# A decoder step's selected-block attention: one semaphore per sample, scores sample by sample, issuing loops written out

## The edit

Each sample has its own two semaphores. The loops that issue the transfers are unrolled in Python, so block addresses in `IDX` and `KVG` are constants. TensorE waits for one sample's transfers, computes that sample's scores for both heads and both halves, and goes on to the next; the loop over halves is now the inner one. Transfers, matmul shapes and their number stay as they are.

```diff
-        blocks_in = sem("blocks_in")
-        pool_in = sem("pool_in")
+        blocks_in = [sem(f"blocks_in{b}") for b in range(NB)]
+        pool_in = [sem(f"pool_in{b}") for b in range(NB)]
...
             eng.wait_ge(idx_ready, 1)
-            with eng.Fori(0, NB) as b:
+            for b in range(NB):
                 for n in range(0, len(slots), 4):
                     some = slots[n:n + 4]
-                    rows = [eng.value_load(m.IDX[0:1, ds(b * (G * TOPK) + slot, 1)]) for slot in some]
+                    rows = [eng.value_load(m.IDX[0:1, b * (G * TOPK) + slot:b * (G * TOPK) + slot + 1]) for slot in some]
                     for slot, row in zip(some, rows):
                         g, s = divmod(slot, TOPK)
                         half = slice(s % 2 * DH, s % 2 * DH + DH)
-                        eng.dma_start(m.KVG[half, ds(b, 1), g, s // 2], d["slc"][ds(row, 1), g]
+                        eng.dma_start(m.KVG[half, b:b + 1, g, s // 2], d["slc"][ds(row, 1), g]
                                       .rearrange("n p c -> p n c"))\
-                            .then_inc(pool_in if eng is nc.gpsimd else blocks_in, 16)
+                            .then_inc((pool_in if eng is nc.gpsimd else blocks_in)[b], 16)
...
-            pe.wait_ge(blocks_in, 20 * NB * 16)
-            pe.wait_ge(pool_in, 10 * NB * 16)
             pe.wait_ge(idx_ready, 2)
-            for half in range(2):
-                rows = slice(half * DH, (half + 1) * DH)
-                for n in range(NBG16):
+            for n in range(NBG16):
+                if n % G == 0:
+                    pe.wait_ge(blocks_in[n // G], 20 * 16)
+                    pe.wait_ge(pool_in[n // G], 10 * 16)
+                for half in range(2):
+                    rows = slice(half * DH, (half + 1) * DH)
                     mm = pe.matmul(m.PS[0:ROWS, 2 + half, :].rearrange("p (a b) -> p a b", b=BLK),
                                    m.QM[rows, n * ROWS:(n + 1) * ROWS], m.KVG[rows, n // G, n % G, :, 0:BLK],
                                    start=(n == 0), stop=(n == NBG16 - 1))
```

## What the kernel has to compute

```python
_, idx = lax.top_k(score, ksel)
...
kg = ks[b][garr, ib]
vg = vs[b][garr, ib]
...
ss = jnp.einsum('qgrd,gqkld->grqkl', qb, kg).astype(jnp.float32) * scale - slopes[...] * dist[:, None]
pp = masked_softmax(ss, (dist >= 0)[:, None], (-2, -1))
return jnp.einsum('grqkl,gqkld->qgrd', pp, vg.astype(jnp.float32))
```

## The kernel as it stood

| what | us |
|---|---|
| median of three runs | 4134.35 |
| the profiled execution, its own time | 4125.61 |
| its span | 4124.0 |
| PE busy in the span | 3528.3 |
| DVE busy | 1357.1 |
| ACT busy | 1346.8 |
| POOL busy | 1491.5 |

### Profiler output for the unedited kernel

The page is one execution under the profiler, slowest core; times in us unless marked ns, Lnnn a source line. Parts: engine busy times, 40 slices in busy tenths (PEclk is TensorE's granted clock), DMA queues, the critical chain, the costliest instruction groups (busy, mean ns, idle before and its releaser), DMA issues. The chain is left out here.

```text
span 4124.0 us, 63868 instructions
## 1 busy us (share of the span) xinstructions
PE 3528.3 (86%) x22287; PEld 3308.2 (80%) x22287; DVE 1357.1 (33%) x2012; ACT 1346.8 (33%) x2200; POOL 1491.5 (36%) x964
## 2 busy tenths in 40 slices
PE   5988886996288887799999996888887799999997
PEld 5966665996067776799999996877776699999997
DVE  3034441002004445444333332044244444343332
ACT  2134441000013443344343442223323234343442
POOL 2300002442302222256666663122122146666663
PEclk9878886997579989899999998999899799999998
DMA  1400002883200001134444442100101124444443
GB/s 69 136 7 0 0 0 79 264 273 115 66 21 32 26 26 58 57 112 136 134 137 150 140 152 84 47 33 25 47 32 52 68 92 137 139 138 135 141 139 120
DMA packets 158154, 372.99 MB, mean 90 GB/s; under 512 B 22411, under 2 KB 78027, under 8 KB 156317
## 3 DMA queue, kind: packets, MB, share of 16 engines
q1 hardware_dynamic: 116828, 310.96, 23.5%
q10 hardware_dynamic: 29440, 32.78, 2.4%
q0 software_dynamic: 11776, 27.80, 2.0%
HBM read 352.76 MB, written 22.89 MB: 91 GB/s over the span
## 5 line engine op out<-in xcount | busy, mean ns | idle before, releaser
L493 POOL TENSOR_TENSOR back_WL<-back_RAW,back_WH 128x1024 fp32r<-128x1024 f32 (+1 forms) x408 | 956.1, 2349 | 681.1 <-ACT back_WH L594 680.5
L532 PE MATMUL PS<-back_TH,back_WH 128*128 128x344 f32 x2112 | 677.4, 321 | 14.6 <-DVE back_TL L703 14.6
L532 PE MATMUL PS<-back_TL,back_WH 128*128 128x344 f32 x2112 | 675.4, 320 | 0.0
L532 PE MATMUL PS<-back_TH,back_WL 128*128 128x344 f32 x2112 | 675.1, 320 | 0.0
L594 ACT ACTIVATE back_WH<-back_RAW 128x1024 fp32r<-128x1024 f32 (+1 forms) x408 | 421.6, 1034 | 523.8 <-DMA back_RAW<-in_w 363.2
L532 PEld LDWEIGHTS PS<-back_TH,back_WH 128*128 128x128 f32 x2112 | 398.4, 189 | 16.3 <-issue 12.1
L532 PEld LDWEIGHTS PS<-back_TL,back_WH 128*128 128x128 f32 x2112 | 398.4, 189 | 0.0
L532 PEld LDWEIGHTS PS<-back_TH,back_WL 128*128 128x128 f32 x2112 | 398.4, 189 | 0.0
L741 DVE TENSOR_TENSOR back_HL<-back_TMP,back_HH 128x344 f32 x132 | 322.6, 2444 | 128.4 <-ACT back_HH L607 128.4
L1066 PE MATMUL PS<-layer_XH,layer_WH 128*128 128x344 f32 x960 | 328.1, 342 | 29.3 <-POOL layer_WL L1016 28.2
L532 PE MATMUL PS<-back_HH,back_WH 128*128 128x344 f32 x1056 | 338.4, 320 | 0.0
(11 more groups left out here) (358 smaller groups left out, 6129.7 us busy)
## 6 DMA issues: line engine op xcount, KB each, us to landing
back_RAW<-in_w SPq DMA_DIRECT2D x360, 512.0 KB, 3.3
layer_AR<-in_cmp SPq DMA_DIRECT2D x192, 128.0 KB, 4.3
layer_AR<-in_cmp POOLq DMA_DIRECT2D x192, 128.0 KB, 4.2
back_RAW<-in_w SPq DMA_DIRECT2D x48, 384.0 KB, 3.1
layer_AR<-in_cmp ACTq DMA_DIRECT2D x128, 128.0 KB, 4.1
layer_WR<-in_w_even SPq DMA_DIRECT2D x54, 256.0 KB, 2.7
layer_WR<-in_w_odd SPq DMA_DIRECT2D x50, 256.0 KB, 2.8
XT<-in_xT SPq DMA_DIRECT2D x4, 1032.0 KB, 7.9
```

Source lines behind the costliest of these rows:

```text
L493: pool.tensor_tensor(lo, raw, hi.bitcast(F32), ALU.subtract).then_inc(wl_ready, 1)
L532: mm = pe.matmul(m.PS[:, bank, 0:CH], wgt[:, t % RING, w], tok[:, k0 + k], start=(k0 + k + n == 0), stop=(last and n == 2 and k == kt - 1))
```

## Expected

The prediction took transfers and then score matmuls, one behind the other ahead of VectorE's softmax step, to bound the changed stretch. From 4134.35 us it took 34 for hidden scores and 3 for unrolled loops: about 4097, range 4087 to 4107.

## Timing with the edit

Faster: a run takes 1.1% less time than it did.

The changed kernel took 4086.85 us in the median, the kernel before, run beside it, 4132.52 us. The ratio is 0.9887 with a 95% interval of 0.9858 to 0.9916: 35 to 59 us less, about 46 by the medians. The changed kernel's four executions took 4079.45, 4081.01, 4092.69 and, at a mean granted clock of 0.64, 6161.81 us, which the median counts and the ratio leaves out. The profiled execution of the changed kernel spans 4079.4 us, that of before 4124.0.

The account below looks back on a forecast made before the run.

Parts of the forecast that it names:

- Transfers and scores stood one behind the other on the path: Before the softmax step: transfers from 1017.0 to 1108.7 without matmuls, then score matmuls alone to 1149, both on the path.
- 33 to 37 us from this, 34 in the sum: Score matmuls: seven eighths move under the transfers, leaving one sample's 3.4 to 6.9 us where there were 40.3.
- so I count 3: Issuing of the transfers: unrolled loops drop register operations on the loop's index, counted as 3 us saved.
- The estimate of 4 to 7 us: Issuing stretch: saving from dropped register operations, 0.05 of 1.12 us per issue at the load, maybe as much at the transfer.
- Loading of longer code would cost some of it: Issuing queues: code loaded once instead of being repeated may give back some of the 4 to 7 us.
- the rival outcome: Issuing code outgrows sequencers: 0.5 us more for 80 issues, fetch 40 us longer, about 4140 us; slower by over 0.2%: 0.03.

## Review

### Why the prediction was wrong

Forecast was 4097 us, 37 under before, in a range of 4087 to 4107. Measured was 4086.85, 0.15 us under the range and about 46 under the kernel run beside it. The direction and the hiding of the scores held; the term for the written-out loops was mis-sized. The interval of the whole gain, 35 to 59 us, still holds 37, so the miss is read from the stretch of the change, from VectorE's writing of the block ids to its first softmax step: it shrank by 48.8 us, from 133.3 to 84.5.

- **Transfers and scores stood one behind the other on the path: right.** That was the reading of 91.7 us with no matmul and 40.3 us with no transfer. The softmax step's wait for the scores fell from 128.7 to 79.9 us, and the stages behind the stretch kept their length to 1.1 us in the profiled executions. The main cause of the gain is the score matmuls of seven samples, which now run under the transfers: behind the last landing 3.7 us are left where there were 39.6. With scores taken by pairs of samples and the hardware loops kept, the stretch lost 34.9 us.
- **33 to 37 us from this, 34 in the sum: right in size (35.9), not by the reason given, and inside the 33 to 37 by luck.** The forecast was 6.9 us for a sample's scores at half clock and 3.4 at full clock, one matmul after the other. The clock was at its half (granted 0.50, which is 1.2 GHz of 2.4) and they took 3.68. What halved them is that matmuls on partitions 0 to 63 and on 64 to 127, which write to different banks, run side by side: they start in twos, 0.85 us from one pair to the next. With only their order changed, and all of them still behind the transfers, the scores fell from 39.6 to 17.0 us, an earlier rise of the clock included; so this and the hiding share much of the 35.9 us and do not add up. No run hid the scores with the halves kept one behind the other: by seven steps of 0.85 us and a last record of 1.06, at the half clock, about 7.0 us would have been left and 32.6 won (an estimate), just short of the 33 to 37; the twos, which the forecast did not have, brought the 35.9. Inside a sample it made no difference which half came first in the program: with four records of one half ahead of four of the other, the last sample took 3.69 us. The Trainium skill, "TensorEngine Tiling (Array Packing)", Key Properties, states that different tiles of the array can execute weight loads and matmuls in parallel, and the traces agree.
- **"so I count 3", in us, off the issuing for the loops written out: wrong, and this is the step that failed.** The estimate of 4 to 7 us was cut to 3 for code that must be loaded. With the loops written out and nothing else changed, the issuing went from 88.9 to 75.6 us and the stretch lost 13.6. In the full change the issuing took 75.9. By medians on ScalarE's queue, 72 operations of 52 ns at the loads are 3.7 us; 33 ns less at each of 80 transfers, 2.6; 17 ns less for each of 80 issue instructions, 1.4; three instructions of 68, 35 and 45 ns at each of eight loop turns, 1.2. That is 8.9 of 13.0 us. The other 4 lie between instructions, 96 of which are gone in all: added up record by record between the first and the last issue, the instructions took 9.2 us less and the time between them 3.9 less, 13.9 before and 10.1 now. At the first turn of the loop 0.45 us passed from the end of the last issue to the next load, where 0.03 pass now. The forecast counted the durations at the loads and a guess for the transfers, and neither the turns nor the gaps.
- **Loading of longer code would cost some of it, or in the rival outcome 0.5 us at each issue: nothing of that size shows.** The instruction queue carried 9 packets in the stretch where it had carried 3, and the longest issue instruction on ScalarE's queue is 1.33 us where it was 0.66, but the median is 0.48 and the issuing is 13 us shorter. The outcome of about 4140 us, slower than before, did not happen. What loading cost, if anything, was not measured by itself.

Had the loops been counted at 13, the sum would have been 4134.35 - 34 - 13, about 4087 us. In a sentence: the kernel got faster because the scores of seven of eight samples moved under the transfers and the last sample's ran in twos (35.9 us), and because the queues issue their transfers faster without the loop's register operations and turns (13 us, forecast at 3).

### What to carry to other kernels

Where a stretch of pure transfers is followed by compute on what they brought, count completions by the unit that compute can start on; what is left on the path is the compute of the last unit. When a queue's own instructions set the pace of small transfers, count all that sit between two issues, the gaps and loop turns with them, before pricing an unrolled loop: here 1.13 us from one issue to the next became 0.96. And before moving matmuls that contract over 64 partitions, look whether two on different halves could start together, as order alone, with nothing hidden, was worth 22.5 us of the stretch here (133.3 to 110.8), an earlier rise of the clock included.

### What the runs showed of the hardware that was not expected

- A matmul on one half of the partitions starts ahead of earlier ones that wait for the other half. With a sample's records in the order of four on one half, then four on the other, all eight were through in 3.69 us, as when the halves alternate; strictly one behind the other in their order, seven steps of 0.85 us and the last one's length would have taken 7 us, or about 6 if the last of the first half and the first of the second had overlapped. The profile does not say which half a record belongs to, so that the twos are one of each half is inferred: of the 64 records of the kernel before, 32 on each half, the first 28 start one by one, then come four twos, then again one at a time. That is where the last four records of the first half and the first four of the second would start together. It also speaks against the build having mixed the halves by itself. The twos in the kernel before, in the weight loads and in busy time by stretch (the clock is the third column from the right):

```profile
1132.70 0.29 PEld L2262 LDWEIGHTS PS<-layer_AR,layer_OT 64*64 64x64 f32 x3 [0.63 <-issue]
1133.55 0.29 PEld L2262 LDWEIGHTS PS<-layer_AR,layer_OT 64*64 64x64 f32 x2 [0.57 <-issue]
1134.40 0.29 PEld L2262 LDWEIGHTS PS<-layer_AR,layer_OT 64*64 64x64 f32 x2 [0.57 <-issue]
1135.32 0.23 PEld L2262 LDWEIGHTS PS<-layer_AR,layer_OT 64*64 64x64 f32 x1 [0.63 <-issue]
```

```profile
1125.00:1130.00 5.00, 5.00 (x7) 1.36 (x6) 0.00 (x0) 0.00 (x0) 0.00 (x0) 0.50 0.00 0
1130.00:1135.00 5.00, 5.00 (x10) 1.54 (x10) 0.00 (x0) 0.00 (x0) 0.00 (x0) 0.50 0.01 3
1135.00:1140.00 5.00, 5.00 (x13) 1.43 (x10) 0.00 (x0) 0.00 (x0) 0.00 (x0) 0.89 0.00 0
```

The Trainium skill, "TensorE: Matmul & The Clock Gate", Step-by-step: what each phase is for, says that matmuls themselves stay in program order and only weight loads are pulled ahead; these traces differ, and the measurement decides.
- The granted clock came back at different points for the same 64 matmuls after a long idleness. With the halves in turn it rose 6 us after the first two records. In the kernel before, after the same 94 us of idleness, it stayed at half through 24 us of records one by one and rose 3.4 us after the first two that started together, 27 us into the scores; with the loops alone written out, after 80 us of idleness, it was again 24 us one by one and then 2.9 us. Whether the twos brought the rise was not tested. In the full change it was at full speed for three pieces of 3.4 us during the transfers and at half for the last sample.
- The time outside the stretch from ids to softmax, with the same instructions, lay between 2973 and 2985 us behind it in the profiled executions of the six kernels. Differences of a few us are therefore read from the stretch, not from the whole time. What moved it was not looked into.
